# Layer 0's mixer: values first, heads of keys and queries beside attention, one set of modulation sums on TensorE

### What does this kernel compute?

```python
# first block, one layer
sh1, sc1, g1, sh2, sc2, g2 = split(silu(c) @ w_mod + b_mod)     # the modulation, for x and for ctx
h = rms_norm(x, norm1_g) * (1 + sc1) + sh1
p = h @ w_in                                                    # columns: u, vg | q | k | v | conv
q, k = axial_rope(rms_norm(q) ), axial_rope(rms_norm(k))        # 4 heads of 2 x 64
ya = chunk_gmlp(u, vg)
a  = softmax(q0 k0^T) - lam * softmax(q1 k1^T); yb = rms_norm(a @ v) * (1 - lam_init)
yc = silu(layer_norm(dwconv31(conv_a * sigmoid(conv_g))))
x = x + g1 * (concat(ya, yb, yc) @ w_out)
h = rms_norm(x, norm2_g) * (1 + sc2) + sh2                      # sc2: "the feed-forward scale", which = 4
x = x + g2 * ((silu(dwconv3(h @ w_gate)) * (h @ w_val)) @ w_down)
```

### What does the change do?

Layer 0's values come right behind the convolution's products, and then key and query of one head after the other; attention begins at the key of head 2. The small products of keys and queries take PSUM banks from the products' four instead of the small ones' four, and other buffers. The eight sums of layer 0's feed-forward scale become matmuls (`mod_products`), with the weights laid out by contraction rows, and ScalarE adds the bias (`mod_kept`). While layer 0's output products run, no modulation sums are placed. Layer 1 keeps its order.

```diff
+        if layer == 0:                                   # weights_plan, the order of the stream
+            for hd in range(H1):
+                pair(w, r(K0 + hd * P, P) + r(Q0 + hd * P, P), [("k", layer, hd), ("q", layer, hd)])
...
+SUMMED_BY_TENSOR = [m for m, mod in enumerate(MODS) if mod[0] == 0 and mod[1] == 4]
...
     def beat(self):
-        for line in (self.after, self.beside, self.steady):
+        self.order += self.summed
+        self.summed = []
+        for line in (self.after, self.beside) + (() if self.held else (self.steady,)):
...
                     self.order += stages
+                    self.summed += [("mod_kept", *args) for name, *args in stages if name == "mod_products"]
...
 def attention(layer):
+    begin = 0 if layer else 1
+    yield from [[]] * begin
...
-        if b > 14 and squares:
+        if begin + b > (14 if layer else 16) and squares:
...
-    heads("k", range(H1))
-    heads("q", range(H1 - 1 + layer))
+    if layer:
+        heads("k", range(H1))
+        heads("q", range(H1))
     for c in range(4):
-        if c == 2:
+        if layer and c == 2:
             w.beside.append(attention(layer))
         w.product(("v", layer, c), now=[("v_out", layer)] if c == 3 else ())
-    heads("q", range(H1 - 1 + layer, H1))
+    for hd in () if layer else range(H1):
+        if hd == 2:
+            w.beside.append(attention(layer))
+        for name, beats in (("k", (["raw"], ["sum"], ["root"], ["norm"], ["rot"], ["out"])),
+                            ("q", (["raw"], ["sum"], ["root", "rot"], ["out"]))):
+            w.product((name, layer, hd), [[("qk_" + s, layer, name, hd) for s in beat] for beat in beats])
...
+    w.held = layer == 0
     for k in range(KT):
         w.product(("out", layer, k), [[("residual", layer, 2, k, 0)]])
     w.settle()
+    w.held = False
...
-    yield from one_each([("mod", m) for m in first + second], 1)
+    for m in first + second:
+        if m in SUMMED_BY_TENSOR:
+            yield [("mod_products", m)]
+        else:
+            yield [("mod", m)]
+        yield []
...
+    def mod_products(n):                                 # tensor_program
+        bank = bank_for("mod", n)
+        w = m.mod_weights(n).rearrange("p (k m) -> p k m", k=KT)
+        q.wait_ge(*at("mod_landed", n))
+        for kk in range(KT):
+            i = mm(bank[:, 0:2], w[:, kk, :], m.c_cols[:, 2 * kk:2 * kk + 2], start=kk == 0, stop=kk == KT - 1)
+        i.then_inc(*sums.inc("mod_taken", n))
...
-        bank = bank_for("qk_sum", layer, name, hd)
+        bank = bank_for("qk_sum", layer, name, hd, small=int(layer > 0))
...
+    def mod_kept(n):                                     # scalar_program
+        layer, which, k, _ = MODS[n]
+        at_k = layer * NT2 + which * KT + k
+        q.wait_ge(*at("mod_taken", n))
+        act(m.mods[:, at_k, :], m.banks.of("mod", n)[:, 0:2], ACT.Identity, bias=m.c("b_mod", 1, at_k)).then_inc(
+            *made.inc("drained", "mod", n))
...
+        if n in SUMMED_BY_TENSOR:                        # gpsimd_program, load
+            src = a["w_mod0"][KT + SUMMED_BY_TENSOR.index(n)]
```

More of the change, by code:

```diff
@@ L128, in weights_plan @@
             pair(w, r(CV0 + 256 + i * P, P) + r(CV0 + i * P, P), [("conv_g", layer, i), ("conv_a", layer, i)])
[L129 to L132, removed]
         if layer:
+            for c in range(2):
+                pair(w, r(K0 + c * 2 * P, 2 * P), [("k", layer, 2 * c), ("k", layer, 2 * c + 1)])
+            pair(w, r(Q0, 2 * P), [("q", layer, 0), ("q", layer, 1)])
+            pair(w, r(Q0 + 2 * P, P), [("q", layer, 2)])
             pair(w, r(Q0 + 3 * P, P), [("q", layer, 3)])
@@ L136, in weights_plan @@
         if layer == 0:
-            pair(w, r(Q0 + 3 * P, P), [("q", layer, 3)])
+            for hd in range(H1):
+                pair(w, r(K0 + hd * P, P) + r(Q0 + hd * P, P), [("k", layer, hd), ("q", layer, hd)])
         pair(w, r(A0, 2 * P), [("u", layer, 0), ("u", layer, 1)])
@@ L244, in __init__ @@
         self.order, self.after, self.beside, self.steady = [], [], [], []
+        self.held, self.summed = False, []
     def beat(self):
-        for line in (self.after, self.beside, self.steady):
+        self.order += self.summed
+        self.summed = []
+        for line in (self.after, self.beside) + (() if self.held else (self.steady,)):
             for task in list(line):
@@ L625, in of, with turn_of, head_of @@
         return self.psum[:, self.prog.counted[1][key] if self.prog.counted else 0, :]
+def turn_of(layer, name, hd):
+    return hd + H1 * (name == "q") if layer else 2 * hd + (name == "q")
+def head_of(layer, turn):
+    return ("kq"[turn // H1], turn % H1) if layer else ("kq"[turn % 2], turn // 2)
 class Memory:
@@ L724, in place, with raw, squares, cosines @@
         return (self.qT2 if name[0] == "q" else self.kT2)[:, at, :]
-    def raw(self, name, hd):
-        if (name, hd) == ("q", H1 - 1):
+    def raw(self, layer, name, hd):
+        turn = turn_of(layer, name, hd)
+        if layer == 0:
+            return (self.tmp[2 + turn] if turn < 2 else (self.mix[:, 0, :], self.mix[:, 1, :], self.rs)[(turn - 2) % 3])
+        if turn == 2 * H1 - 1:
             return self.rs[:, 0:T]
-        return self.tmp[2 + (hd + (H1 if name == "q" else 0)) % 3]
-    def squares(self, name, hd):
+        return self.tmp[2 + turn % 3]
+    def squares(self, layer, name, hd):
+        if layer == 0:
+            return self.tmp[5] if hd == 0 else self.sqacc
         return self.sqacc if (name, hd) == ("q", H1 - 1) else self.tmp[5]
-    def cosines(self, name, hd):
+    def cosines(self, layer, name, hd):
+        if layer == 0:
+            n = turn_of(layer, name, hd) % 2
+            return self.half[12 + n] if hd == 0 else self.vg[:, n, :]
         return self.rs[:, T:2 * T] if (name, hd) == ("q", H1 - 1) else self.half[12 + hd % 2]
@@ L975, in qk_sum @@
         n = 2 * T if name == "k" else NQ[layer]
-        bank = bank_for("qk_sum", layer, name, hd)
+        bank = bank_for("qk_sum", layer, name, hd, small=int(layer > 0))
         q.wait_ge(*at("qk_square", layer, name, hd))
-        token_sums(bank, m.squares(name, hd), n, half[:, 0:P:QK1]).then_inc(*sums.inc("qk_sum", layer, name, hd))
+        token_sums(bank, m.squares(layer, name, hd), n, half[:, 0:P:QK1]).then_inc(*sums.inc("qk_sum", layer, name, hd))
     def qk_norm(layer, name, hd):
-        bank = bank_for("qk_scale", layer, hd)
+        bank = bank_for("qk_scale", layer, hd, small=int(layer > 0))
         q.wait_ge(*at("k_wide", layer, hd))
@@ L987, in qk_rot @@
     def qk_rot(layer, name, hd):
-        bank = bank_for("qk_rot", layer, name, hd)
+        bank = bank_for("qk_rot", layer, name, hd, small=int(layer > 0))
         q.wait_ge(*at("qk_normed" if name == "k" else "qk_raw", layer, name, hd))
-        mm(bank[:, 0:T], m.c("rot1", P), m.raw(name, hd)[:, 0:T], start=True, stop=True).then_inc(
+        mm(bank[:, 0:T], m.c("rot1", P), m.raw(layer, name, hd)[:, 0:T], start=True, stop=True).then_inc(
             *sums.inc("qk_rot", layer, name, hd))
@@ L1115, in head_values @@
         ins.then_inc(*sums.inc("head_values", layer, n))
-    stages = dict(start=start, product=product, pair=pair, norm=norm, final=final, qk_sum=qk_sum, qk_norm=qk_norm, qk_rot=qk_rot, conv_mean=conv_mean,
+    stages = dict(start=start, product=product, pair=pair, mod_products=mod_products, norm=norm, final=final, qk_sum=qk_sum, qk_norm=qk_norm, qk_rot=qk_rot, conv_mean=conv_mean,
                   conv_sums=conv_sums, conv_norm=conv_norm, gmlp=gmlp, att_scores=att_scores, att_turn=att_turn, att_values=att_values,
@@ L1181, in norm @@
                 *made.inc("h_high", layer, which, j))
+    def mod_kept(n):
[4 more added lines that the diff above has]
+            *made.inc("drained", "mod", n))
+        if k == KT - 1:
+            prog.events[("mods", layer, which)] = prog.events[("drained", "mod", n)]
     def final():
@@ L1201, in qk_raw @@
         n = 2 * T if name == "k" else NQ[layer]
-        key, turn = (name, layer, hd), hd + (H1 if name == "q" else 0)
-        bank, raw = m.banks.of(*key), m.raw(name, hd)
+        key, turn = (name, layer, hd), turn_of(layer, name, hd)
+        bank, raw = m.banks.of(*key), m.raw(layer, name, hd)
         q.wait_ge(*at("group", GI[key]))
-        if 3 <= turn < 2 * H1 - 1:
-            q.wait_ge(*at("qk_out", layer, *(("k", turn - 3) if turn - 3 < H1 else ("q", turn - 3 - H1))))
+        if turn >= 5 or (layer and turn >= 3 and turn < 2 * H1 - 1):
+            q.wait_ge(*at("qk_out", layer, *head_of(layer, turn - 3)))
         if name == "q":
@@ L1212, in qk_raw @@
             act(raw[:, 0:n], bank[:, 0:n], ACT.Copy).then_inc(*made.inc("qk_raw", layer, name, hd))
-        if 0 < turn < 2 * H1 - 1:
-            q.wait_ge(*at("qk_sum", layer, *(("k", turn - 1) if turn - 1 < H1 else ("q", turn - 1 - H1))))
-        act(m.squares(name, hd)[:, 0:n], bank[:, 0:n], ACT.Square).then_inc(*made.inc("drained", *key))
```

(23 more changed lines are left out.)

### What does the profiler show before the change?

The page is one execution under the profiler, slowest core; times in us unless marked ns, Lnnn a source line. Parts: engine busy times, 40 slices in busy tenths (PEclk is TensorE's granted clock), DMA queues, the critical chain, the costliest instruction groups (busy, mean ns, idle before and its releaser), DMA issues.

```text
span 2131.8 us, 30651 instructions
## 1 busy us (share of the span) xinstructions
PE 1969.1 (92%) x12320; PEld 1729.2 (81%) x12320; DVE 1525.4 (72%) x2732; ACT 911.4 (43%) x1528; POOL 285.8 (13%) x342
## 2 busy tenths in 40 slices
PE   6988778999999899679998999999999999999998
PEld 6775466788888787579998888879999888879998
DVE  6898979978777879788866477475456477566555
ACT  2424532432333244535545446525444446535443
POOL 2110001222222111002200110001210110001210
PEclk9998778999999989789999999999999999999999
DMA  8332224447766634257755332344555342344443
GB/s 345 109 129 79 80 89 178 176 167 273 271 227 234 237 108 150 99 183 267 267 182 187 123 130 99 129 142 170 193 177 179 121 148 100 123 145 158 179 168 129
DMA packets 70493, 354.28 MB, mean 166 GB/s; under 512 B 7504, under 2 KB 11984, under 8 KB 48080
## 3 DMA queue, kind: packets, MB, share of 16 engines
q1 hardware_dynamic: 44864, 259.51, 34.2%
q0 software_dynamic: 25488, 92.81, 12.5%
HBM read 351.24 MB, written 1.05 MB: 165 GB/s over the span
## 4 chain that ended last, share of the span: by engine, by line
PE 72%; DVE 21%; ACT 3%; issue 2%; DMA 1%; SPq 1%; DVEq 0%; ACTq 0%
PE psum L882 19%; PE psum L884 18%; PE psum L883 18%; DVE sb_mod_scratch L1514 6%; PE psum L942 3%; PE psum L926 3%; DVE r_ring L1485 3%; DVE sb_tmp L1615 2%; DVE sb_tmp L1560 1%; PE psum L1096 1%; PE psum L1113 1%; DVE r_h_lo L1550 1%; DVE sb_cols L1717 1%; DMA sb_modring<-w_modT 1%; PE psum L1087 1%
## 5 line engine op out<-in xcount | busy, mean ns | idle before, releaser
L882 PE MATMUL psum<-r_h_hi,sb_hi 128*128 128x256 f32 (+1 forms) x2512 | 788.9, 314 | 12.0 <-DVE r_ring L1485 11.8
L1136 ACT ACTIVATE sb_hi<-sb_ring 128x1024 fp32r<-128x1024 f32 (+3 forms) x490 | 477.8, 977 | 691.4 <-PE psum L884 626.1
L884 PE MATMUL psum<-r_h_hi,r_ring 128*128 128x256 f32 (+1 forms) x2512 | 770.2, 307 | 0.0
L1485 DVE TENSOR_TENSOR r_ring<-sb_ring,sb_hi 128x1024 fp32r<-128x1024 f32 (+3 forms) x490 | 550.5, 1126 | 260.2 <-ACT sb_hi L1136 259.8
L883 PE MATMUL psum<-r_h_lo,sb_hi 128*128 128x256 f32 (+1 forms) x2384 | 726.5, 305 | 0.0
L882 PEld LDWEIGHTS psum<-r_h_hi,sb_hi 128*128 128x128 f32 x2512 | 477.9, 190 | 70.4 <-issue 23.1
L884 PEld LDWEIGHTS psum<-r_h_hi,r_ring 128*128 128x128 f32 x2512 | 477.7, 190 | 24.4
L883 PEld LDWEIGHTS psum<-r_h_lo,sb_hi 128*128 128x128 f32 x2384 | 453.6, 190 | 21.1
L882 PE MATMUL psum<-r_arena,sb_hi 128*128 128x256 f32 (+1 forms) x704 | 217.9, 309 | 0.0
L883 PE MATMUL psum<-r_arena,sb_hi 128*128 128x256 f32 (+1 forms) x704 | 217.9, 309 | 0.0
L884 PE MATMUL psum<-r_arena,r_ring 128*128 128x256 f32 (+1 forms) x704 | 217.8, 309 | 0.0
(11 more groups left out here) (252 smaller groups left out, 2316.3 us busy)
## 6 DMA issues: line engine op xcount, KB each, us to landing
sb_ring<-w_stream SPq DMA_DIRECT2D x174, 1024.0 KB, 4.8
sb_mix<-w_modT POOLq DMA_DIRECT2D x96, 512.0 KB, 4.7
sb_ring<-w_stream SPq DMA_DIRECT2D x64, 704.0 KB, 4.1
sb_modring<-w_modT POOLq DMA_DIRECT2D x80, 512.0 KB, 3.9
sb_arena<-w_mod SPq DMA_DIRECT2D x8, 512.0 KB, 11.5
sb_ring<-w_stream SPq DMA_DIRECT2D x4, 912.0 KB, 4.4
sb_ring<-w_stream SPq DMA_DIRECT2D x6, 512.0 KB, 3.7
sb_ring<-w_stream SPq DMA_DIRECT2D x4, 768.0 KB, 4.2
```

What stands on the lines that cost most here:

```text
L882: mm(m.now[:, 0:n], hi[:, k, :], z_hi, start=begin, stop=False)
L884: i = mm(m.now[:, 0:n], lo[:, k, :], z_hi, start=False, stop=end)
L1136: act(m.high(grp), m.weights(grp)[0], ACT.Copy).then_inc(*highs.inc("hi", t))
L1485: tt(rounded, plain, m.high(grp).bitcast(F32), ALU.subtract).then_inc(*lows.inc("lo", t))
```

### How long did it take before?

| | |
|---|---|
| median of 3 runs | 2135.04 us (2127.92 to 2136.43) |
| the profiled execution, time and span | 2133.36 us, 2131.8 us |
| TensorE matmul busy | 1969.1 us (92%) |
| VectorE busy | 1525.4 us (72%) |
| ScalarE busy | 911.4 us (43%) |
| GpSimd busy | 285.8 us (13%) |
| chain that ended last: TensorE, VectorE, ScalarE | 72%, 21%, 3% |

### What did the forecast say?

VectorE and TensorE were taken to share layer 0's mixer almost evenly, with TensorE full after the change. 12 (mixer) + 2.5 (pair of sums) - 1 (given back) = 13.5 us off, giving 2121 us, between 2104 and 2138.

### What happened to the run time?

The edit cost 1.5% of the run time.

The changed kernel takes 2163.38 us (median, 2160.12 to 2166.06) against 2134.15 us before in the same comparison: a ratio of 1.0147, with a 95% interval of 1.0122 to 1.0172. It is slower by 29 us. The profiled execution took 2165.58 us.

What follows compares the result with a forecast made beforehand.

Steps and rivals of the forecast that it cites:

- Values first and heads later move work but remove none: Layer 0's mixer: the new order removes no work and puts more products beside attention; no time was priced for it.
- half of that: 12 us: Layer 0's mixer: VectorE alone would save about 24 us, but TensorE fills up, so half, 12 us, comes off.
- 3.5 us for one sum on TensorE: Layer 0's mixer: eight sums moved to TensorE cost 3.5 us each, like early same-shape sums, taking it from 201 to about 229.
- Holding the sums there saves little within them: Layer 0's output products: bound by TensorE, 43.2 of 49 us busy, so holding sums there saves little.
- the pair of sums behind the last residual, 2.5 us: End of layer 0's outputs: this pair stands ahead of the feed-forward norm on the chain; 2.5 us comes off.
- 1 us back: After layer 0's outputs: held sums push later sums toward layer 1's mixer, giving back 1 us.
- The rival, sums in TensorE's order at the low clock, near 2140 us: Attention chain: TensorE's sums add 28 us, VectorE loses 20, tail saves 2.5; no own chance, within 0.5% 0.28, slower 0.18.

### Why was the prediction wrong?

The forecast was 2121 us, faster; the kernel took 2163.38 instead of 2134.15 us. The main cause is the new order of layer 0's values, keys and queries: put alone into the old kernel, with the PSUM banks and buffers that it brought, it took 2156.34 against 2131.12 us, 25 us slower. The second is the sums on TensorE: alone they took 2142.64, 11.5 us slower. The hold of the sums during the output products is neutral within the measurement. Up to the end of layer 0's outputs the parts add up in the traces: the order 19.4 us late (379.9 against 360.5), the sums 11.3 (371.8), the hold 6.4 early, which makes 24.3; the changed kernel was 24.1 late there (384.6). Where the remaining loss behind that point arises is not shown.

*"Values first and heads later move work but remove none; they put more products beside attention."* This is the step that failed most. It priced the order at nothing because the busy sums do not change. What changed is who waits for whom. With the keys and queries of two heads beside attention, ScalarE frees the bank of a query's product, and makes the root that VectorE asks for, only behind the exponentials; those wait for VectorE's maxima, and these for TensorE's scores. From 135 to 236 us TensorE was busy 69 and VectorE 65 of 101 us. One product beside attention took 20.6 us; before, two beats beside it took 12.1. The kernel before showed the price once: the one beat in which query 3's root stood behind the exponentials took 10.7 us, where the same beat took 4.4 and 3.4 in the rounds beside it.

Three links of the round are seen in the traces, and two experiments loosened them. With ScalarE's copy and square of a key or query placed right behind its product, TensorE's waits for that bank fell from 30.5 to 5.5 us and attention from 130.4 to 119.0 us; the kernel took 2152.11 us. With the roots left out, so that ScalarE did not switch tables, VectorE's waits for the roots fell from 22.5 to 13.9 us; the kernel took 2154.64 us. Both intervals touch that of the changed kernel. With the bank freed early one product still took 17.3 us; how much of that is due to the waits for the roots, and how much of the 25 us to the new banks and not to the order itself, stays open.

The Trainium skill ("ScalarE: Activation LUTs", "Table sets: the hidden batching unit") says that exp and sqrt lie in different sets, so each alternation costs two loads, and advises to batch calls by set. The trace agrees: from 140 to 330 us attention's exponentials in the changed kernel have eight loads against six before, and key and query roots five against one, each 1.283 us; with the roots left out, five of the eight went with the five.

*"If both engines stayed as full as now ... half of that: 12 us."* The prediction saw that neither engine is full in the last 48 us of the mixer, and still took the gain from the busy time of the whole 252 us. In the last 43 us before the sub-norms, work is a chain, and both engines are partly idle. There a sum taken off VectorE removed time that overlapped, and a sum on TensorE added its own, since TensorE walks the one list in order. With the sums alone in the old kernel, VectorE's busy time there fell from 30.3 to 19.3 us, TensorE's rose from 23.2 to 38.5, and the stretch grew from 42.7 to 54.0; the four sums in it take 11.8 us of the chain.

*3.5 us for one sum on TensorE.* In the changed kernel three of the eight took 1.80 to 1.88 us at a granted clock of 1.00 (2.4 GHz), three took 3.14 to 3.50 at 0.50 to 0.54 (1.2 GHz for nearly all of the time), and the last two 6.82 together at 0.50: 22.3 us in all instead of 28. In the 42.7 us behind attention before, TensorE was busy 23.2 us and its granted clock averaged 0.62. The Trainium skill ("TensorE: Matmul & The Clock Gate", Part 1) gives the gate two states, 1.2 and 2.4 GHz; the trace agrees for these eight. The early sums, from which the 3.5 us came, do not fit: four of them took 13.8 us on end (from 20.76 us) at a recorded clock of 1.00. What slowed them is not shown.

*"Holding the sums there saves little within them"; the pair of sums behind the last residual, 2.5 us, and 1 us back.* The pair left the chain as forecast, but both sizes were too small. The outputs were read as bound by TensorE, 43.2 of 49 us busy; VectorE was busy 47.8 of the same 49. With the order and the hold, the stretch from the sub-norms to the last of the feed-forward norm's root matmuls took 56.0 us and VectorE was busy 33.5 of them; without the hold it took 62.4, with VectorE busy 54.6. So 6.4 us came off. Most of it does not show at the end: against the kernel before, the first of these was 23.4 us slower and the second 25.2, which is not clear of the noise. Of the 6.4 us, 2.2 had been lost ahead of the outputs, where the two kernels are alike (319.7 against 317.5). Six more sums stood in layer 1's feed-forward with the hold (28 against 22). TensorE's waits for VectorE's weight splits there were 12.8 us with the hold and 9.8 without, but 10.2 in the changed kernel, which has the hold too; so where the rest went stays open.

*The rival, sums in TensorE's order at the low clock, near 2140 us.* It was the right mechanism for the sums: alone they gave 2142.64. That its size came near is partly luck. It set all 28 us of TensorE against 20 us off VectorE; in the runs four of the eight sums, 11.8 us, lay in the chain behind attention, and VectorE's saving did not show in the time. It was given too small a chance, and nothing was set against the order.

### What carries over to other kernels?

Moving work beside a stage that is a chain across engines is not free because the busy sums stay: for each new piece, write down which engine frees its buffer, and what stands ahead of that in that engine's own order. A matmul handed to TensorE can add its full length to a chain that passes through TensorE: here 11.8 us of sums, some at the lower clock, lengthened by 11.3 us a stretch in which TensorE had been busy 23 of 43 us. Look for a beat in the old trace that already has the new neighbourhood; here one stood there, and took 10.7 us instead of about 4. Try each part of a combined change alone; here a neutral part and two losses came in one package.

### What did the runs show of the hardware?

A sum of sixteen matmul records took 1.93 us at a granted clock of 0.99 and another of the same shape 3.41 us at 0.50, eleven microseconds later in the kernel with the sums alone. At the start of the kernel before, sums of this shape took 3.5 us each at a recorded clock of 1.00, so there the recorded clock alone does not give the time. A load of ScalarE's table took 1.283 us, and the root behind it began 0.01 us after its end. Traces of stages that no kernel changed, the second block, differed by up to 6 us between kernels (971.3 to 977.5 us), so a few microseconds read from one trace need a second one beside it.
